# Five first inputs in places of their own, F of round 0 by pieces, the activation table first, and new orders on all engines

## The diff under test

The first five inputs get a normed place each, in buffers that are not yet used, and the third input gets a load place of its own in E1. Their transposes use banks 4 to 7, outside the turn of the projections. F of round 0 takes four banks and multiplies piece by piece; every other projection also waits for each piece where it uses it. The activation function that loads the table comes first on ScalarE. The order lists of all five engines are laid anew, for the start, the loop and the end.

```diff
-        ssx = sbn(2, "ssx", [128, 1])
+        ssx = sbn(4, "ssx", [128, 1])
...
-        xn1 = f2(kk[:])
+        xn_first = [xn[:]] + [f2(t[:]) for t in (Kt[0], Kh[0], Qt[0], gu[0])]
+        def xn_of(x):
+            return xn_first[x] if x < 5 else xn[:]
+        def xin_slot(x):
+            if x == 2:
+                return f2(E1[:]), d_xe, 16
+            k = x if x < 2 else (x - 3) % 2
+            return xin[k][:], d_xin[k], 16 if x < 2 else 16 * ((x - 3) // 2 + 2)
...
             def xT(i):
-                bk = proj_bank(("xT", i))
+                if xo(i) < 5:
+                    bk = SC + xo(i) % 4
+                    bank_of[("xT", i)] = bk
+                    take(bk)
+                else:
+                    bk = proj_bank(("xT", i))
...
-            def weights_in(g):
-                w.wait_ge(a_cast, 3 * (W_ORDER.index(g) + 1))
-                w.wait_ge(v_cast, 5 * (W_ORDER.index(g) + 1))
+            def piece_in(g, c):
+                w.wait_ge(*cast_of(8 * W_ORDER.index(g) + c))
+            def F_first():
+                bks = [proj_bank(("F0", b)) for b in range(4)]
+                w.wait_ge(v_hT, 2)
+                for c in range(8):
+                    piece_in(G_F, c)
+                    for b in range(4):
+                        col = 512 * G_F + 128 * b
+                        mm = e.matmul(banks[bks[b]][:, 0:256], w_in_sb[:, c, col:col + 128], hT[0][:, c, :],
+                                      start=(c == 0), stop=(c == 7))
+                        if c == 7 and b % 2 == 1:
+                            mm.then_inc(t_F, 1)
...
# TensorE, start of its list
-            xT(0), xT(1), F(0, 0), F(0, 1), xT(SI), FS(), Q(0, 0), QS(), Q(0, 1), xT(2), xT(3), F(1, 0), ZA(0, 0), F(1, 1), Q(1, 0), ZA(0, 1), ZAS()
+            xT(0), xT(1), F_first(), xT(SI), FS(), QS(), Q(0, 0), Q(0, 1), xT(2), ZA(0, 0), xT(3), F(1, 0), Q(1, 0), F(1, 1), ZA(0, 1), ZAS(), ZBS()
...
# ScalarE
+            def tables():
+                w.wait_ge(g_one, 1)
+                e.activation(rso[0][:], mhalf[:], AF.Square)
-            xsq(0), xsq(1), bounds(), cast(0, 0), cast(0, 1), xsq(SI), F(0, 0), F(0, 1), cast(1, 0), cast(1, 1), FS(), xsq(2), ln(0), cast(2, 0)
+            bounds(), xsq(0), xsq(1), cast(0, 0), xsq(SI), cast(0, 1), tables(), xsq(2), F(0, 0), F(0, 1), cast(1, 0), FS(), cast(1, 1), ln(0)
...
# GpSimd
-            resets(), ones(), xnn(0), zeros(), xnn(1), xnn(SI), xnn(2), xnn(3), gQS(), gKS(), gK(0), gKh(0), gKhS(), gQ(0), vpow(0), PmS(), vpow(1)
+            ones(), zeros(), xnn(0), xnn(1), xnn(SI), resets(), xnn(2), xnn(3), gK(0), gKS(), gQS(), gQ(0), gKhS(), gKh(0), vpow(0), vpow(1), xnn(4)
...
# SyncE, the loads
-            xl(0), par_in(), xl(1), weights(0), xl(SI), weights(1), xl(2), weights(2), xl(3), weights(3), prep_in(), weights(4), weights(5)
-            mask_in(), xl(4), weights(6), weights(7), weights(8), const_in(), xr(0), xl(5), s0l(0), vst(SI), s0l(1), s0l(2), s0x(1, 0), xr(1)
+            par_in(), xl(0), xl(1), xl(SI), weights(0), xl(2), weights(1), xl(3), weights(2), weights(3), weights(4), weights(5), prep_in()
+            weights(6), mask_in(), xl(4), weights(7), weights(8), xl(5), const_in(), s0l(0), xr(0), vst(SI), s0l(1), xr(1), s0l(2), s0x(1, 0)
```

More of the change, by code:

```diff
@@ L230, in build_nc @@
         d_par, d_prep, d_mask, d_const, d_vp, d_vs, d_sp = (sem(n) for n in ("d_par", "d_prep", "d_mask", "d_const", "d_vp", "d_vs", "d_sp"))
+        d_xe = sem("d_xe")
         d_xin = [sem("d_xin%d" % k) for k in range(2)]
@@ L310, in xT @@
                 for c in range(8):
-                    mm = e.transpose(pb[:, hs(c)], (xn1 if xo(i) == 1 else xn)[:, hs(c)], idb[:])
+                    mm = e.transpose(pb[:, hs(c)], xn_of(xo(i))[:, hs(c)], idb[:])
                 mm.then_inc(t_xT, 1)
                 freed[bk] = (v_hT, xo(i) + 1)
-            def weights_in(g):
-                w.wait_ge(a_cast, 3 * (W_ORDER.index(g) + 1))
-                w.wait_ge(v_cast, 5 * (W_ORDER.index(g) + 1))
+            def piece_in(g, c):
[11 more added lines that the diff above has]
+                            mm.then_inc(t_F, 1)
+                for b in range(4):
+                    freed[bks[b]] = (a_F, b // 2 + 1)
             def feat(g, r, bp, full, read):
@@ L321, in feat @@
                 w.wait_ge(v_hT, xo(TILES[r][1]) + 1)
-                weights_in(g)
                 for bl in range(2):
@@ L325, in feat @@
                     for c in range(8):
+                        piece_in(g, c)
                         mm = e.matmul(banks[bk][:, bl * 256:(bl + 1) * 256], w_in_sb[:, c, col:col + 128], hT[r % 2][:, c, :],
@@ L511, in I @@
                 rows(G_I, i, t_I, v_I)
-            xT(0), xT(1), F(0, 0), F(0, 1), xT(SI), FS(), Q(0, 0), QS(), Q(0, 1), xT(2), xT(3), F(1, 0), ZA(0, 0), F(1, 1), Q(1, 0), ZA(0, 1), ZAS()
-            ZB(0, 0), Q(1, 1), ZB(0, 1), ZBS(), U(0, 0), U(0, 1), V(0), scores_sample(), US(), V(1), scores(0), V(SI), I(0), I(1), V(2), I(SI)
-            o_u(0), I(2), scores(1), V(3), I(3), prepare(), state(1, 0), o_u(1), mix(0), ZA(1, 0), onT(0), state(1, 1), ZB(1, 0), mix(1), ZB(1, 1)
-            ZA(1, 1), out(0, 0), out(0, 1), xT(4), state(1, 2), U(1, 0), onT(1), U(1, 1), state(1, 3), out(1, 0), out(1, 1), xT(5)
+            xT(0), xT(1), F_first(), xT(SI), FS(), QS(), Q(0, 0), Q(0, 1), xT(2), ZA(0, 0), xT(3), F(1, 0), Q(1, 0), F(1, 1), ZA(0, 1), ZAS(), ZBS()
@@ L517, in tensor @@
+            ZB(0, 0), scores_sample(), Q(1, 1), ZB(0, 1), V(0), V(1), U(0, 0), US(), U(0, 1), I(0), scores(0), I(1), V(SI), V(2), I(SI), scores(1)
+            o_u(0), I(2), I(3), V(3), prepare(), state(1, 0), onT(0), mix(0), ZA(1, 0), ZB(1, 0), o_u(1), mix(1), state(1, 1), ZB(1, 1), ZA(1, 1)
+            out(0, 0), onT(1), out(0, 1), state(1, 2), xT(4), U(1, 0), U(1, 1), state(1, 3), out(1, 0), xT(5), out(1, 1)
             for r in range(2, NR - 1):
                 (a, b), (c, d), (n0, n1), s = TILES[r - 1], TILES[r], following(r), SI if r == SQ else None
-                mix(s), o_turn(r), scores(a), F(r, 0), F(r, 1), scores(b), o_u(a), state(r, 0), ZA(r, 0), onT(s), Q(r, 0), out(s, 0), out(s, 1)
@@ L520, in tensor @@
[L520 to L523, removed]
+                o_turn(r), mix(s), F(r, 0), scores(a), F(r, 1), scores(b), o_u(a), state(r, 0), ZA(r, 0), onT(s), Q(r, 0), mix(a), out(s, 0)
@@ new lines, in tensor @@
+                out(s, 1), Q(r, 1), onT(a), o_u(b), state(r, 1), mix(b), ZA(r, 1), ZB(r, 0), out(a, 0), out(a, 1), ZB(r, 1), onT(b), state(r, 2)
+                U(r, 0), xT(n0), U(r, 1), V(c), state(r, 3), out(b, 0), V(d), I(c), out(b, 1), xT(n1), I(d)
+            scores(12), F(7, 0), o_u(12), scores(13), F(7, 1), Q(7, 0), Q(7, 1), mix(12), I(14), onT(12), o_u(13), mix(13), out(12, 0), V(14)
+            out(12, 1), onT(13), V(15), U(7, 0), I(15), out(13, 0), out(13, 1), scores(14), U(7, 1), o_u(14), scores(15), ZB(7, 0), ZA(7, 0)
@@ L547, in xsq @@
                 x = xo(i)
-                w.wait_ge(d_xin[x % 2], 16 * (x // 2 + 1))
-                if x in (1, 2):
+                buf, landed, count = xin_slot(x)
+                w.wait_ge(landed, count)
+                if 1 <= x < 5:
                     w.wait_ge(a_xsq, x)
-                    w.wait_ge(g_xn, x - 1)
-                elif x >= 3:
+                elif x >= 5:
                     w.wait_ge(t_xT, x)
-                e.activation(f2(szb[:]) if x < 3 else xn[:], xin[x % 2][:], AF.Square, accum_out=ssx[x % 2][:]).then_inc(a_xsq, 1)
+                if x >= 4:
+                    w.wait_ge(g_xn, 3 * (x - 4) + 1)
+                e.activation(f2(szb[:]) if x < 5 else xn[:], buf, AF.Square, accum_out=ssx[x % 4][:]).then_inc(a_xsq, 1)
             def psum(key):
@@ L561, in F @@
                 w.wait_ge(v_scan, r)
+                if r == 0:
+                    e.activation(Tt[:, 2 * bp, :], psum(("F0", 2 * bp))[:, 0:256], AF.Tanh, scale=0.5)
+                    e.activation(Tt[:, 2 * bp + 1, :], psum(("F0", 2 * bp + 1))[:, 0:256], AF.Tanh, scale=0.5).then_inc(a_F, 1)
+                    return
                 e.activation(half(Tt, 256, bp), psum((G_F, r, bp)), AF.Tanh, scale=0.5).then_inc(a_F, 1)
@@ L606, in ZB @@
                 if r == 0:
-                    w.wait_ge(a_xsq, 3)
+                    w.wait_ge(a_xsq, 5)
                 e.activation(half(szb, 256, bp), psum((G_ZB, r, bp)), AF.Silu).then_inc(a_ZB, 1)
@@ L637, in U @@
                     w.wait_ge(v_cast, DVE_ALL)
+                if r == 0:
+                    w.wait_ge(t_xT, 5)
                 if r >= 2:
@@ L735, in bounds @@
                 e.activation(lncol[:, :, 1], lncol[:, :, 0], AF.Tanh, scale=0.5).then_inc(a_lb, 1)
-            xsq(0), xsq(1), bounds(), cast(0, 0), cast(0, 1), xsq(SI), F(0, 0), F(0, 1), cast(1, 0), cast(1, 1), FS(), xsq(2), ln(0), cast(2, 0)
[L738 to L742, removed]
```

(60 more changed lines are left out.)

## The computation

```
def _mixer_layer(x, s0, ...):                       # one layer
    h = _rms_norm(x, norm_g)
    proj = einsum('bld,de->ble', h, w_in)           # 1024 -> 3584, in seven groups of 512
    q, f, i, z_a, u, v, z_b = split(proj)
    forget = lb + (1 - lb) * sigmoid(f)
    o_a, s_new = _hgrn2_chunked(silu(q), log(forget), 1 - forget, i, s0)   # recurrence over tokens
    o_a = _rms_norm(o_a, hgrn_norm_g) * silu(z_a)
    v_n = _layer_norm(gelu(v), sgu_ln_g, sgu_ln_b)
    o_b = gelu(u) * _chunk_spatial_mix(v_n, w_s, b_s) * silu(z_b)
    return x + einsum('ble,ed->bld', concat([o_a, o_b]), w_out), s_new, v_n[:, L - n_open:]

y = _rms_norm(layer(x), final_norm_g)               # prompt (8, 2048, 1024), sample (128, 8, 1024)
```

## Baseline

| what | us |
|---|---|
| median of 3 runs | 390.31 (388.62 to 390.89) |
| profiled execution, its own time | 391.2 |
| span of its slowest core | 389.6 |
| TensorE (PE) matmuls busy | 331.9 (85% of the span) |
| VectorE (DVE) busy | 269.7 (69%) |
| ScalarE (ACT) busy | 261.6 (67%) |
| GpSimd (POOL) busy | 212.2 (54%) |

### Profiler output for the unedited kernel

The page is one execution under the profiler, slowest core; times in us unless marked ns, Lnnn a source line. Parts: engine busy times, 40 slices in busy tenths (PEclk is TensorE's granted clock), DMA queues, the critical chain, the costliest instruction groups (busy, mean ns, idle before and its releaser), DMA issues.

```text
span 389.6 us, 8982 instructions; the slowest of 8 cores (382.6 to 389.6 us)
## 1 busy us (share of the span) xinstructions
PE 331.9 (85%) x2808; PEld 235.4 (60%) x2808; DVE 269.7 (69%) x591; ACT 261.6 (67%) x519; POOL 212.2 (54%) x188
## 2 busy tenths in 40 slices
PE   0286398989899899999999999999899999979980
PEld 0165287634676687578657865677648765735840
DVE  0327597769654999679967996667378648775853
ACT  3339969856554697579766976587648983783832
POOL 2512480044272548644865485718982777566773
PEclk9999599989699999999999999999999999989997
DMA  7988999997342536351625153400640043300243
GB/s 198 294 267 217 315 269 259 298 246 218 111 135 83 172 101 215 84 190 56 217 84 190 54 191 108 164 2 3 216 162 3 18 146 108 110 2 1 87 163 129
DMA packets 36913, 57.31 MB, mean 147 GB/s; under 512 B 2818, under 2 KB 20098, under 8 KB 36868
## 3 DMA queue, kind: packets, MB, share of 16 engines
q1 hardware_dynamic: 36868, 56.76, 46.6%
HBM read 42.85 MB, written 13.89 MB: 146 GB/s over the span
## 4 chain that ended last, share of the span: by engine, by line
PE 46%; ACT 13%; DVE 12%; issue 11%; POOL 8%; DMA 7%; SPq 1%; POOLq 0%; DVEq 0%; ACTq 0%
PE bank L326 19%; PE bank L473 11%; PE bank L348 8%; DMA gu<-w_out 3%; DMA idf<-c_idf 3%; ACT Tt L570 2%; DVE Spb L910 2%; ACT L570 2%; DVE t1all L972 2%; PE bank L311 2%; POOL xres L1153 1%; ACT L597 1%; DMA xin<-xp 1%; SPq L1198 1%; ACT on L677 1%
## 5 line engine op out<-in xcount | busy, mean ns | idle before, releaser
L326 PE MATMUL bank<-hT,w_in_sb 128*128 128x256 bf16 x1280 | 152.7, 278 | 8.1 <-DVE w_in_sb L783 6.1
L326 PEld LDWEIGHTS bank<-hT,w_in_sb 128*128 128x128 bf16 x1280 | 125.5, 100 | 27.0 <-issue 9.6
L473 PE MATMUL bank<-w_out_sb,mixT 128*128 128x512 bf16 x272 | 63.0, 385 | 4.4 <-POOL mixT L1182 3.0
L348 PE MATMUL bank<-w_in_sb,hT 128*128 128x512 bf16 x256 | 59.7, 382 | 0.4 <-DVE hT L798 0.3
L473 PEld LDWEIGHTS bank<-w_out_sb,mixT 128*128 128x128 bf16 x272 | 26.5, 99 | 35.3 <-issue 6.4
L1153 POOL TENSOR_TENSOR xres<-xres,gf_bc 128x1024 f32<-128x1024 f32 (+1 forms) x17 | 38.1, 2242 | 13.0 <-ACT xres L725 13.0
L348 PEld LDWEIGHTS bank<-w_in_sb,hT 128*128 128x128 bf16 x256 | 24.3, 99 | 27.9 <-issue 3.5
L1182 POOL TENSOR_TENSOR mixT<-t1all,gu 128x512 bf16<-128x512 bf16 x16 | 20.5, 1281 | 29.9 <-DVE t1all L972 29.6
L996 DVE TENSOR_TENSOR xres<-bank,xres 128x512 f32<-128x512 f32 x34 | 23.1, 685 | 15.7 <-PE bank L473 15.3
L1137 POOL TENSOR_TENSOR rso<-rso,mhalf 128x4 f32<-128x4 f32 x17 | 17.6, 1036 | 28.9 <-DVE rso L947 28.9
L661 ACT ACTIVATE vhat<-gv,vrs 128x512 bf16<-128x512 f32 x16 | 12.4, 807 | 29.7 <-DVE vrs L863 29.7
(11 more groups left out here) (180 smaller groups left out, 716.3 us busy)
## 6 DMA issues: line engine op xcount, KB each, us to landing
xin<-xp SPq DMA_DIRECT2D x16, 512.0 KB, 5.7
xres<-xp SPq DMA_DIRECT2D x16, 512.0 KB, 4.8
yp<-xres SPq DMA_DIRECT2D x14, 512.0 KB, 3.3
xres<-w_in SPq DMA_DIRECT2D x20, 256.0 KB, 7.2
s0buf<-s SPq DMA_DIRECT2D x16, 256.0 KB, 2.9
ss_o<-s0buf SPq DMA_DIRECT2D x16, 256.0 KB, 2.6
mixT<-w_in SPq DMA_DIRECT2D x8, 256.0 KB, 6.6
s0buf<-w_in SPq DMA_DIRECT2D x5, 256.0 KB, 8.3
```

Source lines behind the costliest of these rows:

```text
L326: mm = e.matmul(banks[bk][:, bl * 256:(bl + 1) * 256], w_in_sb[:, c, col:col + 128], hT[r % 2][:, c, :], start=(c == 0), stop=(c == 7))
L348: mm = e.matmul(banks[bk][:], src[:, c, :], w_in_sb[:, c, 512 * g:512 * g + 512], start=(c == 0), stop=(c == 7))
L473: mm = e.matmul(banks[bk][:], mixT[yo(i) % 2][:, c, :], w_out_sb[:, c, 512 * hf:512 * hf + 512], start=(c == 0), stop=(c == 7))
```

## Forecast, written ahead of the run

The prediction took TensorE to bound the steady loop and sought the gain in the start: of some 15 us there it kept some 8, plus 1 from the tail and smaller waits, for 381.5 us, range 376 to 388.

## Measured

Change in run time: +3.9%.

The changed kernel took 405.3 us (median of 4, 404.09 to 407.64) against 390.6 us for the kernel before (median of 4). The ratio, taken over the executions not set aside as slow, is 1.0388, interval 1.0293 to 1.0483. The change made the kernel slower, where a gain was forecast. This number can't be read without the cores' clocks: in each of the four executions of the changed kernel two to six cores ran at a mean clock near 0.89, and the time is that of those cores.

What follows compares the result with a forecast made beforehand.

Steps and rivals of the forecast that it cites:

- the loop as a fixed block: Steady loop, 140 to 360 us: bound by TensorE, which works 209 of 220 us, so new orders can win little.
- The forecast's strongest other side: First x loads delay every group and new orders cost 2% of the loop, ending at 393 us; slower by over 0.5%: 0.06.
- the projections F of round 0: Start: run piece by piece under the weight loads, F should end near 21 us instead of 26.1, 5 us won.
- The wait of 7.68 us: Start: TensorE's idle time before the fourth input's transpose; with five places and earlier orders nearly all of it goes.
- not 9: Whole kernel: the gain kept, some 8 us from the start plus 1 us from the tail and smaller waits.
- The start was to leave 8 us: Start: of some 15 us won, some 8 stay, as the first sample state is used at about 96 instead of 104.
- an early TensorE meets loads that come no earlier: End of the start: loads move no fewer bytes, so TensorE meets the sample state's load and only some 8 us stay.
- The loop's new orders: Steady loop: the new order lists were taken as worth nothing on balance.

## Looking back

### Why the prediction was wrong

**The main cause.** With the new start, some pairs of cores get a granted clock of 0.81 of full speed from 67 us to 229 us, and the slowest core sets the time. In the measurement that the prediction was about, two to six of the eight cores had it in every execution: those cores took 401.4 to 405.8 us, and the rest, with the same program, 380.5 to 386.4. Further runs counted this on three chips. On one, the new start with the old loop showed it in 9 of 11 executions (median 402.16 us), the kernel before in 4 of 20, and the changed kernel with zeros for the projections in none of 12 (388.39 us). On another, the changed kernel had slowed pairs in five of six executions (median 403.81 us), and the kernel before in none of 11 (one had a whole die slowed). On the last, the changed kernel had none in ten (388.19 us).

The Trainium skill ("TensorE: Matmul & The Clock Gate", Part 1, "Seeing it yourself") describes a peak-current limiter that takes TensorE to 13/16 of its clock, 81.2%, under dense matmuls of several cores of a die, and that zeros don't trip. The measured 0.81 and the zeros agree. The Trainium skill has a whole die fall, and advises to budget the lower clock for all-core dense work. Here pairs of cores fell while others of the same die stayed at 1.00, and the loop of the kernel before, dense on all eight cores, ran at 0.98 to 1.00 from 140 to 360 us, so the measurement decides.

**The step that failed.** The prediction took the loop as a fixed block behind the start, with TensorE busy 209 of 220 us at a clock of 0.99, whatever start came before it. On the slowed cores the clock was 0.81 through the loop's first half instead, and from 140 to 180 us TensorE got through 278 matmuls where an undisturbed core got through 343. The forecast's strongest other side was orders that cost 2% of the loop; a lower clock was not among its terms. (Its sum there is loose as well: 4.4 us above the kernel before would be about 395, and 393 comes out only if the start still gives some 2 us.) The time of 381.5 us and the range of 376 to 388 rest on that block.

**How the lost clock became time.** Up to the first output projection the slowed cores lose little: they reach it at a mean of 110.3 us, the other four at 108.4. Core 3, slowed, reaches it at 109.86 us and core 1, which never shows 0.81, at 110.96. By the same later projection core 1 is at 219.76 us and core 3 at 234.89, 15 us behind, and it stays 15 us behind (301.88 and 317.02). The windows between these points (busy us of each engine with its instructions, granted clock, DMA share, GB/s), core 1 and then core 3:

```profile
110.96:219.76 108.80, 104.75 (x962) 77.00 (x960) 87.26 (x206) 83.83 (x175) 68.35 (x56) 1.00 0.42 132
...
109.86:234.89 125.03, 123.11 (x962) 85.11 (x960) 83.63 (x204) 84.58 (x175) 68.97 (x56) 0.82 0.40 120
```

For the same 962 matmuls TensorE is busy 18.4 us longer on core 3, and idle 2.1 us less. Nearly all of the lost clock comes through as time.

**What held.** In the new start the projections F of round 0 multiply piece by piece, as each piece of their weights is cast. They end at 19.96 us on core 3, where 21 was forecast and 26.1 stood before. The wait of 7.68 us before the transpose of the fourth prompt tile is gone.

**What was mis-sized.** Where the clock held, the changed kernel took 388.19 us against 390.52, so 2.3 us were won, not 9. That lies at the edge of the forecast range, so the start's gain was too large in the forecast even without the clock.

- The start was to leave 8 us, by a first use of the sample state at 96 instead of 104 us. That 104.00 was the slowest core; the mean over the cores was 101.4 before, 98.6 in the measurement and 99.9 in a rerun in which no clock fell to 0.81. The first output projection moved from a mean of 112.1 us to 109.4 and 110.0. The new start alone, with the old loop, took 387.15 us: 3.4 us won.
- That an early TensorE meets loads that come no earlier was right; the 8 us kept from it were too many. The constants landed at a mean of 91.2 us before and 91.4 in the measurement. On the slowest core of the rerun they landed at 96.85 us, VectorE waited 6.1 us for them and TensorE 6.8 us behind it, but so late only on one pair of cores. With the constants loaded ahead of w_out such waits stood at w_out (5.7 and 6.8 us), and the one execution without slowed pairs took 390.9 us. This points to the stream of loads as a whole as the bound; no run made that stream shorter.
- The loop's new orders were taken as worth nothing. With the old start they took 391.99 us, 1.5 us more than the kernel before. The wait that grew is TensorE's for GpSimd's product into mixT, 6.2 us in four places where it was 3.0 us in one.

**What stays open.** What in the new start brings the 0.81 is not shown. TensorE pauses there for some 6 us, falls to 0.50 and returns to 1.00 about 4 us before the 0.81 sets in. But the same pause and return stand in traces where no 0.81 follows, with zeros and on cores that keep 1.00, so they are not enough; and the kernel before, whose own pause comes earlier (7.68 us, before 44.37), showed slowed pairs in 4 of 20. With three SiLUs ahead of the logarithms on ScalarE the time was 387.34 us and one of seven executions had a pair near 0.9. That run moved the pause and the matmuls behind it at once, and the changed kernel itself was not timed beside it on that chip, so it isn't settled which of these decides. Nor is it known why one chip showed the pairs in none of ten executions of the changed kernel and another in five of six; on which chip the measurement itself ran is not on record.

### What to carry to other kernels

When all cores run one program, look at every core's clock before any row: 22.7 us more of TensorE time with the same 2808 matmuls was neither orders nor waits. A new start can lose more through the clock than it wins in gaps, so time it on more than one chip. Run it once with zeros, beside the same kernel with its own data: if the time returns (388.39 us here, against about 402 for the new start with the old loop), the data have a part in it and the schedule alone doesn't cost it. And where the loads land no earlier (91.4 us here against 91.2), an earlier start wins little: 3.4 us here where 8 were forecast.

### What the runs showed of the hardware

- A third level of TensorE's clock, 0.81, beside 0.50 and 1.00. In the measurement it began between 67 and 68 us on four cores of two dies, and ended between 229 and 231 us, some 162 us later, while the loop went on (37.71 us busy of the 40 from 260 to 300 us, at 1.00).
- It fell on pairs (0 and 1, 2 and 3, 4 and 5, 6 and 7), one to four of them in an execution, and which ones changed from execution to execution.
- The chip, or its hour, decides as well: the same program took 388.19 us on one and 403.81 us on another.
- In the kernel before, a different form came now and then: one whole die at a mean clock of 0.81 to 0.84, and 423.97 and 424.98 us. With the new start and the old loop it came once, in nine executions on one chip (0.83 to 0.88, 414.24 us).
